# Neighbourhood attention: two heads' scores side by side, own outputs in pairs, and weight buffers opened earlier

**Profiler page.** How to read it: one execution, slowest core, us unless ns; L and a number is a source line. 1 busy time by engine, 2 the same in 40 slices (tenths; PEclk the granted TensorE clock), 3 DMA queues, 4 the chain that set the end, 5 groups by cost and what they waited for, 6 DMA issues and landing times.

```text
span 563.5 us, 9273 instructions; the slowest of 8 cores (559.6 to 563.5 us)
## 1 busy us (share of the span) xinstructions
PE 539.9 (96%) x3700; PEld 472.5 (84%) x3700; DVE 407.0 (72%) x633; ACT 318.1 (56%) x412; POOL 15.2 (3%) x18
## 2 busy tenths in 40 slices
PE   4998999999999999999999999999999989999994
PEld 1276999888877898899999998877897879999883
DVE  3386855898776674687677764778689467999883
ACT  5633453433325552765645346876994458888951
POOL 0000000000000000001122100000000000000000
PEclk9999999999999999999999999999999989999998
DMA  8987786610340525406322229999889999999940
GB/s 242 340 261 256 223 291 209 215 74 35 113 149 2 180 84 181 192 1 187 124 76 76 76 89 284 339 325 324 300 299 317 344 307 344 343 336 305 344 145 37
DMA packets 21938, 117.88 MB, mean 209 GB/s; under 512 B 2168, under 2 KB 6664, under 8 KB 9096
## 3 DMA queue, kind: packets, MB, share of 16 engines
q1 hardware_dynamic: 21896, 117.30, 62.4%
HBM read 116.76 MB, written 0.53 MB: 208 GB/s over the span
## 4 chain that ended last, share of the span: by engine, by line
PE 76%; DMA 8%; DVE 6%; ACT 6%; issue 2%; SPq 1%; ACTq 0%; DVEq 0%
PE BANK L601 55%; PE PG L704 5%; DMA RAW<-in_stream 5%; DMA XT<-in_xt 3%; PE PG L731 2%; ACT HI L942 2%; PE PG L748 2%; PE PM L718 2%; PE BANK L660 1%; DVE LO L544 1%; DVE XT L1323 1%; PE BANK L678 1%; PE BANK L690 1%; PE PG L775 1%; PE PG L797 1%
## 5 line engine op out<-in xcount | busy, mean ns | idle before, releaser
L544 DVE TENSOR_TENSOR LO<-RAW,HI 128x2048 fp32r<-128x2048 f32 x72 | 162.0, 2258 | 21.0 <-ACT HI L942 19.8
L601 PE MATMUL BANK<-HI,HS 128*128 128x256 f32 x880 | 162.1, 286 | 1.6 <-DVE LO L544 1.2
L942 ACT ACTIVATE HI<-RAW 128x2048 fp32r<-128x2048 f32 x72 | 136.1, 1895 | 26.5 <-DMA RAW<-in_stream 16.7
L601 PEld LDWEIGHTS BANK<-HI,HS 128*128 128x128 f32 x880 | 137.0, 192 | 4.8 <-issue 2.4
L601 PE MATMUL BANK<-LO,HS 128*128 128x256 f32 x440 | 124.4, 283 | 0.0
L601 PE MATMUL BANK<-HS,HI 128*128 128x512 f32 (+1 forms) x384 | 110.8, 366 | 0.0
L601 PEld LDWEIGHTS BANK<-LO,HS 128*128 128x128 f32 x440 | 84.3, 192 | 0.0
L601 PEld LDWEIGHTS BANK<-HS,HI 128*128 128x128 f32 x384 | 69.7, 188 | 10.3 <-issue 0.2
L601 PE MATMUL BANK<-HS,LO 128*128 128x512 f32 (+1 forms) x192 | 69.6, 362 | 0.0
L1292 DVE CUSTOM_DVE_ANT_0 RAW<-RAW,CB 128x1024 f32<-128x1024 f32 x36 | 44.1, 1225 | 27.6 <-DMA RAW<-in_stream 26.5
L601 PE MATMUL BANK<-HI,H2H 128*128 128x256 f32 x168 | 48.7, 290 | 0.0
(11 more groups left out here) (273 smaller groups left out, 790.7 us busy)
## 6 DMA issues: line engine op xcount, KB each, us to landing
RAW<-in_stream SPq DMA_DIRECT2D x100, 1024.0 KB, 10.5
XT<-in_xt SPq DMA_DIRECT2D x4, 1024.0 KB, 12.9
BIAS<-in_bias SPq DMA_DIRECT2D x8, 320.0 KB, 9.5
RAW<-in_stream SPq DMA_DIRECT2D x2, 512.0 KB, 5.5
G<-gate_rows SPq DMA_DIRECT2D x2, 512.0 KB, 12.2
CSTG<-in_cst SPq DMA_DIRECT2D x1, 640.0 KB, 6.6
CB<-in_c SPq DMA_DIRECT2D x1, 512.0 KB, 3.7
XO<-in_xo SPq DMA_DIRECT2D x1, 512.0 KB, 12.0
```

Source lines behind the costliest of these rows:

```text
L544: ins = engine.tensor_tensor(part(LO, k, *c), part(RAW, k, *c), high_cols(p, *c).bitcast(F32), ALU.subtract)
L601: last = pe.matmul(to, l, r, start=(k == 0 and m == 0), stop=(k == n - 1 and m == 2))
L942: F(high_cols(p, 0, width), part(RAW, k, 0, width), ACT.Copy).then_inc(hi_done, 1)
```

**Starting point.**

| what | before |
|---|---|
| time, median of 2 runs | 563.8 us |
| the profiled execution's own time | 565.27 us |
| span of its slowest core (core 5), from the first to the last instruction | 563.5 us |
| spans of the eight cores | 559.6 to 563.5 us |
| TensorE matmul (PE) busy | 539.9 us (96%) |
| VectorE (DVE) busy | 407.0 us (72%) |
| ScalarE (ACT) busy | 318.1 us (56%) |
| DMA moved | 117.88 MB, mean 209 GB/s |
| chain that ended last | PE 76%, DMA 8%, DVE 6%, ACT 6% |

**Task.**

```python
def neighborhood_attention(q, k, v, rpb):
...
    s = jnp.einsum('bhrqd,bhrjkd->bhrqjk', qg, k_band).astype(jnp.float32) + bias.astype(jnp.float32)
    s = jnp.where(col_mask[:, None, :], s, NEG_INF)
    p = jax.nn.softmax(s.reshape(bsz, NA_HEADS, rows, GRID_W, wr * GRID_W), axis=-1)
    p = p.reshape(s.shape).astype(v.dtype)
    o = jnp.einsum('bhrqjk,bhrjkd->bhrqd', p, v_band)
...
# chunk_gated_linear_attention, per chunk of tokens
        o = jnp.einsum('bhid,bhdv->bhiv', qn, state)
        state = an[..., None] * state + jnp.einsum('bhjd,bhjv->bhdv', kn, vn)
...
        ff = (jax.nn.silu(h @ w_ffn_gate[l]) * (h @ w_ffn_up[l])) @ w_ffn_down[l]
```

**Change tried.** The scores of heads 2i and 2i+1 are computed together, one on array rows 0 to 63 and one on rows 64 to 127, into two PSUM tensors (PG and PM) instead of one after the other into PG; TensorE does this in every even step, after the transposes and the values' product, and VectorE takes both heads there. PM must have been read before the scores may overwrite it. The modulation's gate transposes go into the other half of PM beside the query transposes. The own outputs of the linear attentions' heads 4 to 7, which use half of the array's rows, are issued in pairs in turn. The two spread weight buffers move to token columns that nothing reads after piece GV1 and are open from there on; the loads of the first three biases are issued after GV1 too, into the tokens of block 0, and the others after NV. Biases and gates are stored in blocks of 128 and 256 columns in strides of the token rows. A fourth buffer holds transposed weights (NPT).

```diff
@@ -113,12 +113,12 @@
 
 
 
-JOINS = [("spread", LAST_HS, P_GATE[-1]), ("keys", P_NV[1], NP), ("na", P_G[0] + 9, P_PR[-1]), ("bias", P_GATE[-1], NP),
+JOINS = [("spread", P_GV1, P_GATE[-1]), ("keys", P_NV[1], NP), ("na", P_G[0] + 9, P_PR[-1]), ("bias", P_GATE[-1], NP),
          ("gates", P_PR[-1], NP)]
 ROOM_OF = {RING + 2 * n + j: name for n, (name, _, _) in enumerate(JOINS) for j in range(2)}
 UNTIL = {RING + 2 * n + j: until for n, (_, _, until) in enumerate(JOINS) for j in range(2)}
 
...
@@ -127,8 +127,9 @@
 _free += [(JOINS[(k - RING) // 2][1] + 1, k) for k in range(RING, RAWS)]
 for _e in STREAM:
     _free = [f for f in _free if _e[0] != "w" or _e[1] <= UNTIL.get(f[1], NP)]
-    _free.sort(key=lambda f: f[0])
+    _free.sort(key=lambda f: (f[1] in SPREAD and _e[0] != "w", f[0]))
     _at, _k = _free.pop(0)
+    OPEN_FROM[_e] = _at
     if _e[0] == "w":
         _from = max(_from, int(_at) if _at < 2 else math.ceil(_at))
     SLOT[_e], BEFORE[_e] = _k, _last.get(_k)
...
+
+BIAS_AT = {}
+for _h, _at in enumerate([P_GV1 + 1] * 3 + [LAST_HS + 1] * 5):
+    _e = next(e for e in STREAM if OPEN_FROM[e] >= _at)
+    if _h > 4:
+        _e = STREAM[STREAM.index(_e) + _h - 4]
+    BIAS_AT.setdefault(_e, []).append(_h)
+
...
 PG_USES = (["rs"] + [f"st{c}" for c in range(6)] + ["base"] + [f"lv{l}" for l in range(NL)]
-           + [f"s{h}" for h in range(8)] + ["dn"])
-PM_USES = ([f"kd{c}" for c in range(6)] + ["qt", "oa", "nq", "gt"] + [f"pt{h}" for h in range(8)] + ["ot0", "mt0", "mt1"]
+           + [f"s{h}" for h in range(0, 8, 2)] + ["dn"])
+PM_USES = ([f"kd{c}" for c in range(6)] + ["qt", "oa", "nq"] + [f"pt{h}" for h in range(8)] + ["ot0", "mt0", "mt1"]
            + ["xt"] + [f"ut{i}" for i in range(KF)])
 PG_AT = {n: i for i, n in enumerate(PG_USES)}
 PM_AT = {n: i for i, n in enumerate(PM_USES)}
...
-GT_AT = NA_AT
 NA_STEPS = 10
+PV_AT = [4, 6, 8, 9]
 OT0_AT = NA_AT + NA_STEPS + 2
...
         chunk = lambda j: hs_at + j * T * 4 + (OWN + 1) * P * 4
-        raw_place = [raw_at + k * COLS * 4 for k in range(RING)] + [chunk(0), chunk(7) + NAT * 4]
+        raw_place = [raw_at + k * COLS * 4 for k in range(RING)] + [chunk(0) + 2 * P * 4, chunk(8) + 2 * P * 4]
         for first in (pxo_at, wk + 22528, hs_at + 48 * 1024, hs_at):
...
 
-        PAIRS = [at(f"PAIR{j}", chunk(15) if j == 7 else chunk(j) + 1024, [P, 2, 256]) for j in range(8)]
-        GATES, GG = PAIRS[0:6], PAIRS[6:8]
-        BIAS = [at(f"BIAS{h}", chunk(8 + h) if h < 7 else ss_at, [P, NAT]) for h in range(8)]
+        by_block = lambda ap: ap.rearrange("p (a b) -> p a b", b=P)
+        GONE = at("GONE", hs_at, [P, 16, T])
+        GATES = [GONE[:, 2 * (j // 2):2 * (j // 2) + 2, (4, 1)[j % 2] * P:(4, 1)[j % 2] * P + 256] for j in range(6)]
+        GG = [GONE[:, 6 + 2 * j:8 + 2 * j, 4 * P:6 * P] for j in range(2)]
+        BIAS = [GONE[:, r:r + 5, q * P:(q + 1) * P] for r, q in ((0, 0), (5, 0), (10, 0), (6, 1), (11, 1), (6, 2), (11, 2))]
+        BIAS.append(by_block(at("BIAS7", ss_at, [P, NAT])[:, :]))
         NW = at("NW", q_at + 4096, [P, 2, P])
...
         PM = ctx.enter_context(nc.psum_tensor("PM", [P, T], F32))
+        SCORES = [PG, PM]
         gates_dr = nc.dram_tensor("gate_rows", [2, KD, P], F32).ap()
...
                     if name == "spread":
-                        sp.wait_ge(unit_done, UNITS_TO[LAST_HS])
+                        sp.wait_ge(unit_done, UNITS_TO[P_GV1])
                     if name == "keys":
...
                     sp.dma_start(LUP[:, :, :, :], lup).then_inc(lup_ld, 16)
-                if e == ("w", P_G[1]):
-
-                    sp.wait_ge(unit_done, UNITS_TO[LAST_HS])
                 if e == ("w", P_NV[0]):
 
                     sp.wait_ge(unit_done, UNITS_TO[P_GK1])
                     sp.dma_start(NW[:, :, :], nwb.to_broadcast([P, 2 * P]).rearrange("p (a b) -> p a b", b=P)
                                  ).then_inc(nw_ld, 16)
-                if e[0] == "w" and P_G[1] <= e[1] < P_G[1] + 4:
-                    j = e[1] - P_G[1]
-                    if j == 3:
-                        sp.wait_ge(pm_done, PM_AT["oa"] + 1)
-                    for h in (2 * j, 2 * j + 1):
-                        sp.dma_start(BIAS[h][:, :], bias[h]).then_inc(x_bias_ld[j], 16)
+                if e in BIAS_AT:
+                    for h in BIAS_AT[e]:
+                        sp.wait_ge(unit_done, UNITS_TO[P_GV1 if h < 3 else LAST_HS])
+                        if h == 7:
+                            sp.wait_ge(pm_done, PM_AT["oa"] + 1)
+                        sp.dma_start(BIAS[h], by_block(bias[h])).then_inc(x_bias_ld[h // 2], 16)
                 if e == ("w", P_GATE[2]):
 
                     sp.wait_ge(gt_ready, 1)
...
                 pe.wait_ge(v_ready, 32)
-                for h, (tile, rows) in enumerate(HEADS):
-                    to = PM[:, head_cols(h)]
-                    pe.matmul(to, A[:, PLACE[h], :], VO[:, h // 4, (h % 4) * P:(h % 4 + 1) * P], start=True, stop=False)
-                    pe.matmul(to, QD[0][rows, tile, :], SS[rows, tile, 0, :], start=False, stop=False)
-                    last = pe.matmul(to, QD[1][rows, tile, :], SS[rows, tile, 1, :], start=False, stop=True)
+                for group in ((0,), (1,), (2,), (3,), (4, 5), (6, 7)):
+                    heads = [(PM[:, head_cols(h)], h) + HEADS[h] for h in group]
+                    for to, h, tile, rows in heads:
+                        pe.matmul(to, A[:, PLACE[h], :], VO[:, h // 4, (h % 4) * P:(h % 4 + 1) * P], start=True, stop=False)
+                    for d in range(2):
+                        for to, h, tile, rows in heads:
+                            last = pe.matmul(to, QD[d][rows, tile, :], SS[rows, tile, d, :], start=False, stop=(d == 1))
                 last.then_inc(pm_done, 1)
 
             def attend(k):
 
-                if k < 8:
+                if 1 <= k <= 8:
+                    pe.wait_ge(p_scaled, k)
+                    if k % 2:
+                        pe.wait_ge(pg_free, PG_AT[f"s{k - 1}"] + 1)
+                    turn(f"pt{k - 1}", [NS[(k - 1) % 2][:, n * P:(n + 1) * P] for n in range(5)])
+                if k in PV_AT:
+                    pair = PV_AT.index(k)
+                    pe.wait_ge(pt_ready, 2 * pair + 2)
+                    for n in range(5):
+                        for h in (2 * pair, 2 * pair + 1):
+                            last = pe.matmul(PV[ROWS[h % 2], pair * P:(pair + 1) * P], NV[:, n, h * 64:(h + 1) * 64],
+                                             NPT[h % 4][:, n * P:(n + 1) * P], start=(n == 0), stop=(n == 4))
+                    last.then_inc(pv_done, 1)
+                if k < 8 and k % 2 == 0:
                     take_pg(f"s{k}")
                     if k == 0:
                         pe.wait_ge(nq_ready, 1)
                         pe.wait_ge(nk_ready, 8)
                         pe.wait_ge(nv_ready, 10)
-                    rows = ROWS[k % 2]
+                    pe.wait_ge(pm_free, PM_AT[f"pt{k - 1}" if k else "nq"] + 1)
                     for lo, hi in ((0, HALF), (HALF, NAT)):
-                        last = pe.matmul(PG[:, lo:hi], NQ[rows, k // 2, :], NK[rows, k // 2, lo:hi], start=True, stop=True)
-                    last.then_inc(pg_done, 1)
-                if 1 <= k <= 8:
-                    pe.wait_ge(p_scaled, k)
-                    turn(f"pt{k - 1}", [NS[(k - 1) % 2][:, n * P:(n + 1) * P] for n in range(5)])
-                if k >= 3 and k % 2:
-                    pair = (k - 3) // 2
-                    pe.wait_ge(pt_ready, 2 * pair + 2)
-                    for n in range(5):
-                        for h in (2 * pair, 2 * pair + 1):
-                            last = pe.matmul(PV[ROWS[h % 2], pair * P:(pair + 1) * P], NV[:, n, h * 64:(h + 1) * 64],
-                                             NPT[h % 3][:, n * P:(n + 1) * P], start=(n == 0), stop=(n == 4))
-                    last.then_inc(pv_done, 1)
+                        for m in range(2):
+                            last = pe.matmul(SCORES[m][:, lo:hi], NQ[ROWS[m], k // 2, :], NK[ROWS[m], k // 2, lo:hi],
+                                             start=True, stop=True)
+                            if hi == NAT:
+                                last.then_inc(pg_done if m else even_done, 1)
 
...
                     pe.wait_ge(nqtok_ready, 2)
+                    pe.wait_ge(ada_used, NADA - len(ADA_PE))
+                    take_pm("nq")
+                    pe.transpose(PM[0:KD, HALF:HALF + P], MOD[:, 16:24], IDENT)
+                    pe.transpose(PM[0:KD, HALF + P:HALF + 2 * P], MOD[:, 40:48], IDENT)
                     turn("nq", [NQTOK[:, n * P:(n + 1) * P] for n in range(4)])
                 if NA_AT <= p < NA_AT + NA_STEPS:
                     attend(p - NA_AT)
-                if p == GT_AT:
-
-                    take_pm("gt")
-                    pe.wait_ge(ada_used, NADA - len(ADA_PE))
-                    pe.transpose(PM[0:KD, 0:P], MOD[:, 16:24], IDENT)
```

(61 more changed lines are left out.)

**Forecast.** TensorE was taken to set the pace, with the weight stream close behind. Savings of 6.7 us, less 1.2 for PM, plus 0.3 for a gap, gave 5.8 us less: 558.0 us, range 554.5 to 562.5.

**After the run.** The edit cost 2.6% of the run time.

The changed kernel takes 578.91 us (median of 9 runs) against 563.93 us (8 runs of the kernel before beside them): ratio 1.026, 95% interval 1.0248 to 1.0273. It is 15.0 us slower, where 5.8 us less were forecast.

What follows compares the result with a forecast made beforehand.

Steps and rivals of the forecast that it cites:

- two buffers and three biases go into the empty queue: Weight stream, 310 to 320 us: 1 MB buffers and 0.32 MB biases move about 9 us of transfer into idle queue time.
- the pairs as a matter of TensorE and PM alone: Attention steps: eight score stages of 1.27 us become four, 5.1 us less TensorE work, against 1.2 us for PM.
- The term for reading PM: First two pairs of attention scores: TensorE waits until ScalarE has read PM, charged 1.2 us.
- the own outputs in pairs: Linear attentions' heads 4 to 7: two half-row heads side by side save some 0.8 us, 1.6 us for both pairs.
- the feed-forward: Feed-forward, where TensorE and the DMA queue are both full: takes as long as before.
- the early buffers feed the attention: Transfers moved earlier let the weight stream keep up with the shorter TensorE work; about 9 us of transfer.
- one wait of 17.22 us for weights: Attention steps of the kernel before: the one exception to a chain running along TensorE, read as 17.22 us.
- The way to the other side that was named: Full DMA queue: 512-byte bias pieces halve the rate, 4.8 us more; with two late PM handovers 566 us.

**Why the prediction was wrong.**

The kernel became slower by 15.0 us (563.93 to 578.91 us, ratio 1.026). Two causes make up this loss, and each was removed by itself. On the mean span of the cores at a granted clock of 0.975 or more (574.0 us after, 561.3 us before), issuing the three biases behind the next weights gave back 6.8 us, forming VectorE's low parts (which TensorE needs of each piece of weights) ahead of the pair's bias additions gave back 7.7 us, and both together gave back 15.0 us, which ended 2.3 us under the kernel before. With the biases behind and one head in each step again, the time was that of the kernel before, ratio 1.0004 (0.9986 to 1.0022).

**The step that failed first: "two buffers and three biases go into the empty queue".** The forecast read the empty queue from 310 to 320 us, but the biases were issued at 253 us, at the end of piece GV1. There too the queue stood still, as no buffer was open, but only up to that moment (DMA share 0.00 up to 254 us after the change): in the kernel before the share was 0.49 from 250 to 260 us and 0.59 from 260 to 270 us. The same event that allowed the biases also opened the buffer for the next weights, those of piece NK0 (keys of the neighbourhood attention), which TensorE reaches after three other pieces. The biases were put ahead of them: these weights were issued 2.6 us later and took 10.9 us instead of 6.0 us to reach ScalarE. TensorE stood for 5.5 us, and its granted clock was 0.50 for most of the next product group. The stage behind was 8.1 us late, 7.5 us of it since the end of GV1. With the three biases issued behind these weights instead, TensorE had no such wait. The Trainium skill (DMA: Bandwidth & Descriptors, "Queues, rings and completion order") says that each DMA engine takes up the descriptors of one ring in their order. The trace agrees: NK0's weights took 4.9 us longer from issue to ScalarE behind the biases than in the kernel before.

**The step that failed second: the pairs as a matter of TensorE and PM alone.** The forecast took 5.1 us off TensorE and charged 1.2 us for the reading of PM. The work did go: a pair's scores take about 1.3 us instead of twice 1.27 us. What it put at nothing is VectorE's order of work. Before, each step had one bias addition and one low part. In pairs, two additions and a normalisation stand between the scores and the next low part, so that it ends 5.2 us after the scores (374.19 to 379.38 us), while TensorE has only one piece and the transposes of one head to do. So TensorE waited 7.2 us for low parts in four waits where the kernel before waited 1.2 us in two, and VectorE stood for 3.4 to 4.5 us ahead of each of the last three pairs, in time that would have held a 2.3 us low part. The attention stage grew from 46.7 to 53.3 us. With the low parts first, and nothing else changed, it took 45.3 us.

**A saving smaller than forecast, with both causes removed:** the stage is then 45.4 us, 1.3 us under the kernel before, where 5.1 less 1.2, so 3.9 us, were forecast. Its later rounds are shorter (9.8 us for a pair instead of 11.1 us), but the first takes 13.3 us (352.1 to 365.4 us) where the first two heads took 9.3 us before (353.9 to 363.2 us). In it the low part still stands behind the additions: TensorE waits 1.4 us for it and 0.9 us for PM, and the piece behind the first of these waits takes 4.63 us instead of 3.06 us, most of it at a granted clock of 0.50 (from 359 to 361 us). The term for reading PM itself was about right: 1.2 and 0.9 us ahead of the first two pairs, where the kernel before stood for 0.8 us ahead of its first scores, so 1.3 us more against the 1.2 us charged.

**Right in size, in part by luck, but no gain by itself:** the own outputs in pairs. Heads 4 to 7 took 4.1 us and take 2.4 us, so 1.7 us less, where 1.6 us were forecast. The forecast priced every such head by the first one, 0.85 us; the other three took about 1.05 us each, as their first product took 0.42 us and not 0.22 us, and a pair takes 1.1 to 1.3 us where the forecast left 0.9 us. The Trainium skill (TensorEngine Tiling (Array Packing), "Key Properties") says that a change of the tiling mode drains the array; the trace agrees, in that before the change a product took 0.41 or 0.42 us where the product ahead of it used another number of rows and 0.22 us elsewhere, and pairs make fewer such changes. With one head in each step again and the biases behind, the own outputs were still in pairs, but their gain was gone by the second norm: ScalarE's longest wait for weights in the output stage was 9.2 us instead of 6.5 us.

**Right:** the feed-forward kept its length (the first to the last of its transposes 61.1 us before, 61.0 us after). **Not shown:** that the early buffers feed the attention. With the buffers opened late and all eight biases loaded late the stage took 57.9 us, and 53.3 us with the buffers early and three biases loaded in between, but both were moved at once.

**Misread:** the "one wait of 17.22 us for weights" in the attention of the kernel before is the time from the issue of a load to its landing; ScalarE waited 1.9 us for weights there. No term of the sum rests on it.

**The way to the other side that was named**, biases in 512-byte pieces that slow a full queue, isn't what made the loss: with the biases behind and one head in each step the biases were still loaded in pieces of 512 bytes, and the time was that of the kernel before. They did move slowly: from 254 to 260 us, with nearly all packets under 2 KB, the core moved 172 GB/s at a DMA share of 0.68, and 230 GB/s at the same share from 251 to 257 us with the weights first and the biases behind. How much of NK0's delay comes from the small pieces, and how much from the bytes ahead of it, was not separated.

**Open:** the median grew by 15.0 us, the mean of the cores by 12.8 us. The cores lie further apart after the change (567.9 to 577.8 us), and the slowest sets the time. The granted clock goes with this: of the cores compared here, those with a mean clock of 0.988 or more took 571.8 us on average, the others 575.0 us. In the profiled execution the piece behind the first low-part wait of the attention, 1.4 us on every core, took 4.5 to 4.6 us on five cores and 3.1 us on three. Why the clock fell there on some cores and not on others was not tried.

**What to carry to other kernels.**

A load that is allowed earlier belongs behind the loads that are needed first, above all where one event opens both: look at what the same semaphore releases and at who reads it first. Whether a queue is empty is read at the time at which the new loads are issued. When two steps are joined on one engine, write down the program order of every other engine that serves them, and move work that waits for nothing ahead of the wait; VectorE's 72% busy did not tell that it would be late. A gain in one stage can be lost in the next: here ScalarE waited longer for weights there.

**What the runs showed of the hardware.**

An idle TensorE paid twice. It stopped at about 264.8 us; the granted clock was 1.00 up to 267 us, 0.79 in the next microsecond and 0.50 (the lower of its two levels, 1.2 GHz) from 268 us on, before it had work again at 270.3 us. The first product group after the wait took 5.61 us, the next of the same kind 3.52 us: 2.1 us on top of 5.5 us of waiting. The same is seen in small in the attention, where the piece after a 2.9 us wait took 4.26 us (core 5) instead of 3.1 us. These waits cost more than the time for which they last. It is not so after every wait: behind the two waits of 1.4 us in the middle of the attention the pieces took 3.14 us (core 0).
